# Compressed keys ahead of the queries, query sums by query, and one score matmul for two branches

### What is the reference?

```python
def nsa_shared_kv(x, c, gain, mod_w, mod_b, w_kv, cmp_pos, cmp_w1, cmp_w2, k_gain):
    h = modulate(x, gain, shift, scale)
    kv = (h @ w_kv).reshape(B, T, 6, N_KV, HEAD_DIM)       # six projections of 512 columns
    k_cmp = rms_norm(compress(kv[:, :, 0], 0), k_gain[0])  # blocks of 32 tokens, stride 16
    v_cmp = compress(kv[:, :, 1], 1)                       # gelu(flat @ cmp_w1[i]) @ cmp_w2[i]
    k_slc = rms_norm(kv[:, :, 2], k_gain[1]); v_slc = kv[:, :, 3]
    k_win = rms_norm(kv[:, :, 4], k_gain[2]); v_win = kv[:, :, 5]
...
def nsa_attention(h, kv, w_in, q_gain, w_o):
    proj = h @ w_in                                        # 2048 query columns, 48 gate columns
    q = rms_norm(proj[..., :2048].reshape(B, T, N_KV, GROUP, HEAD_DIM), q_gain)
    gates = jax.nn.sigmoid(proj[..., 2048:])
    # per head: scores = q k^T * HEAD_DIM**-0.5 - slope * distance, for cmp, slc and win keys,
    # three softmaxes, three weighted sums of values, merged by the gates
    return out @ w_o
```

### What does the change do?

The modulation pieces of `kv` are dealt out anew (0, 3, 4, 4, 4, 3 for the six chunks; before, 3 in each). The phase `cmp` stands ahead of all four query chunks, and `h_op` of the attention is made in its first step; PE waits for all 16 tiles before the first query chunk. The blocks are made one chunk earlier. The sums of the queries' squares come from 32 matmuls that have 128 squares as the stationary operand and one column of ones as the moving one, so the result already has a query on each partition; the two transposes and a copy are gone. The scores of the selected and the window keys come from one matmul.

```diff
+    "P4": "sssEsEsEsmmssEmm",
+    "F0": "sUssEsEsEsEss",
...
-                ("kvf", 0, "F3"), ("kvf", 1, "P3"), ("kvf", 2, "P3"), ("kvt", 3, "P3"), ("kvf", 4, "P3"),
+                ("kvf", 0, "F0"), ("kvf", 1, "P3"), ("kvf", 2, "P4"), ("kvt", 3, "P4"), ("kvf", 4, "P4"),
                 ("kvt", 5, "P3"))]))
-            phases.append(("q", [Chunk("q", 0, "F3", ("q", 0))]))
-            phases.append(("cmp", [Chunk("cmp", 0, "P0", ("cmp", 0))]))
-            phases.append(("q1", [Chunk("q", 1 + i, "P3", ("q", 0)) for i in range(3)]))
+            phases.append(("cmp", [Chunk("cmp", 0, "F0", ("cmp", 0))]))
+            phases.append(("q", [Chunk("q", i, "P3", ("q", 0)) for i in range(4)]))
...
-                "q": (SH1_1, SC1_1, False), "up10": (SH2_1, SC2_1, True)}
+                "cmp": (SH1_1, SC1_1, False), "up10": (SH2_1, SC2_1, True)}
...
-            act.activation(r_q, banks[0:16, 1, 0:T], ACT.Sqrt, scale=1.0 / HD, bias=eps[0:16, :]) \
+            act.activation(q_scale, banks[:, 1, 0:32], ACT.Sqrt, scale=1.0 / HD, bias=eps[:, :]) \
...
-            dve.reciprocal(r_q, r_q).then_inc(query_rms_inverted, 1)
-            dve.wait_ge(query_rms_inverted, 1)
-            dve.tensor_scalar(r_q, r_q, float(HD) ** -0.5, None, ALU.mult).then_inc(rms_inverted, 1)
+            dve.reciprocal(q_scale, q_scale).then_inc(query_rms_inverted, 1)
...
-            dve.wait_ge(query_rms_turned, 1)
-            dve.tensor_copy(q_scale, banks[:, 2, 0:32]).then_inc(keys_normed, 1)
+            dve.wait_ge(query_rms_inverted, 1)
+            dve.tensor_scalar(q_scale, q_scale, float(HD) ** -0.5, None, ALU.mult).then_inc(keys_normed, 1)
...
-                last = pe.matmul(banks[0:16, 1, 0:T], pick[:, NH - 1 - h:2 * NH - 1 - h],
-                                 squares[:, T * h:T * (h + 1)], start=(h == 0), stop=(h == NH - 1))
+                for qb in range(2):
+                    last = pe.matmul(banks[:, 1, 16 * qb + h:16 * qb + h + 1],
+                                     squares[:, T * h + P * qb:T * h + P * (qb + 1)], ones[:, 0:1], start=True,
+                                     stop=True, skip_group_check=True)
...
-            pe.wait_ge(rms_inverted, 3)
-            for qb in range(2):
-                last = pe.transpose(banks[:, 2, 16 * qb:16 * (qb + 1)], r_q[:, P * qb:P * (qb + 1)],
-                                    ident[0:16, 0:16])
-            last.then_inc(query_rms_turned, 1)
...
-                pe.matmul(banks[:, i % 2, 0:keys], query, k_slc[:, T * g:T * g + keys], start=True, stop=True,
-                          skip_group_check=True)
-                pe.matmul(banks[:, i % 2, T:T + keys], query, k_win[:, T * g:T * g + keys], start=True,
-                          stop=True, skip_group_check=True)
+                pe.matmul(banks[:, i % 2, :].rearrange("p (b k) -> p b k", b=2)[:, :, 0:keys], query,
+                          scratch[:, 4096:6144].rearrange("p (b k) -> p b k", b=2)[:, :, T * g:T * g + keys],
+                          start=True, stop=True, skip_group_check=True)
...
-                if e == 3 and name == "kv" and not first and cur.first.loc in (3, 4):
-                    i = cur.first.loc - 3
+                if e == 3 and name == "kv" and cur.first.loc in (2, 3):
+                    i = cur.first.loc - 2
...
-                if name == "kv" and not first and cur.first.loc in (3, 4):
-                    i = cur.first.loc - 3
+                if name == "kv" and cur.first.loc in (2, 3):
+                    i = cur.first.loc - 2
...
+                if name == "q" and u == 0:
+                    pe.wait_ge(h_ready, KT * (h_index("cmp") + 1))
```

More of the change, by code:

```diff
@@ L430, in build @@
         key_rms_spread = sem("key_rms_spread")
-        query_rms_turned = sem("query_rms_turned")
         keys_normed = sem("keys_normed")
@@ L528, in build @@
         r_k = area[0:16, 3584:3584 + T]
-        r_q = area[0:16, 3840:3840 + T]
         r_c = area[:, 4096:4096 + NB]
@@ L713, in attention_pe @@
             pe.matmul(banks[:, 5, 0:NB], ones[:, :], sq_c, start=True, stop=True).then_inc(square_sums, 1)
-            pe.wait_ge(zsum, BY_NAME["q1"][-1].n["zsum"] + 1)
+            pe.wait_ge(zsum, BY_NAME["q"][-1].n["zsum"] + 1)
             for h in range(NH):
@@ L1025, in evacuate @@
                     act.activation(squares[:, 4096:6144], scratch[:, 4096:6144], ACT.Square).then_inc(keys_squared, 1)
-                done_q = 0 if kind == "cmp" else prev.first.loc if kind == "q" and prev.first.loc else None
-                if e == 2 and done_q is not None:
+                if e == 2 and kind == "q":
                     act.wait_ge(zsum, prev.first.n["zsum"] + 1)
-                    o = TPC * T * done_q
+                    o = TPC * T * prev.first.loc
                     act.activation(squares[:, o:o + TPC * T], q_raw[:, o:o + TPC * T], ACT.Square) \
@@ L1172, in make_h @@
                 dve.wait_ge(mod_ready, ready)
-                if name == "q":
+                if name == "cmp":
                     dve.wait_ge(blk_lo, 2)
@@ L1399, in operand_wait @@
                     pe.wait_ge(blk_lo, 2)
-                if name in H_OF and name != "head":
+                if name == "q" and u == 0:
+                    pe.wait_ge(h_ready, KT * (h_index("cmp") + 1))
+                if name in H_OF and name not in ("head", "cmp"):
                     pe.wait_ge(h_ready, KT * h_index(name) + (2 * (u + 1) if u else 1))
@@ L1441, in step @@
                     last.then_inc(summed, 1)
-                operand = h_op if name in ("head", "sgu_v", "sgu_u0", "sgu_u1", "kv", "q", "q1", "gate") or \
+                operand = h_op if name in ("head", "sgu_v", "sgu_u0", "sgu_u1", "kv", "q", "gate") or \
                     name.startswith("up") else act_op
```

### Where does the old version spend its time?

One profiled execution on the slowest core, in us unless ns is written; L12 is line 12 of the kernel. 1 busy time (PEld: TensorE's weight loads), 2 busy tenths in 40 slices (PEclk: granted clock), 3 DMA queues, 4 the chain that ended last, 5 costly groups with the idle time before them and its releaser, 6 DMA issues.

```text
span 2587.6 us, 38557 instructions
## 1 busy us (share of the span) xinstructions
PE 2518.0 (97%) x14006; PEld 2170.7 (84%) x14006; DVE 2157.4 (83%) x2596; ACT 1251.6 (48%) x1654; POOL 384.0 (15%) x205
## 2 busy tenths in 40 slices
PE   7999999999999999999999999899999999999999
PEld 5778888887888888888888888688788888888887
DVE  7889898999999899988999877688989756765666
ACT  3436344535554355435544444573555435543553
POOL 0000210131120012001142300273112001200110
PEclk9999999999999999999999989899999999999999
DMA  9998688886878877787767877207677655555554
GB/s 373 380 358 330 246 339 330 328 329 259 301 279 318 328 281 285 298 334 294 276 245 279 321 266 292 113 2 299 258 289 277 239 183 194 183 190 195 180 179 147
DMA packets 94313, 685.49 MB, mean 265 GB/s; under 512 B 10466, under 2 KB 10466, under 8 KB 11234
## 3 DMA queue, kind: packets, MB, share of 16 engines
q1 hardware_dynamic: 93746, 681.27, 70.3%
q10 hardware_dynamic: 432, 2.38, 0.2%
HBM read 681.51 MB, written 2.10 MB: 264 GB/s over the span
## 4 chain that ended last, share of the span: by engine, by line
PE 82%; DVE 9%; DMA 4%; issue 2%; ACT 2%; POOL 0%; DVEq 0%; SPq 0%; ACTq 0%
PE banks L1526 48%; PE banks L1530 24%; DMA raw<-in_stream 4%; DVE raw L1113 3%; DVE w_lo L1097 3%; PE banks L1481 1%; PE banks L1484 1%; PE banks L1483 1%; ACT w_hi L929 1%; PE banks L786 1%; DVE temp L1181 1%; PE banks L750 1%; PE banks L1501 1%; PE banks L772 1%; PE banks L789 0%
## 5 line engine op out<-in xcount | busy, mean ns | idle before, releaser
L929 ACT ACTIVATE w_hi<-raw 128x1024 fp32r<-128x1024 f32 x841 | 875.5, 1055 | 990.2 <-PE banks L1530 559.4
L1097 DVE TENSOR_TENSOR w_lo<-raw,w_hi 128x1024 fp32r<-128x1024 f32 x841 | 1092.3, 1322 | 305.8 <-ACT w_hi L929 304.2
L1526 PE MATMUL banks<-h_op,w_hi 128*128 128x512 f32 x3808 | 1199.0, 396 | 5.2 <-DVE w_lo L1097 4.6
L1530 PEld LDWEIGHTS banks<-h_op,w_lo 128*128 128x128 f32 x3808 | 716.4, 188 | 169.5
L1530 PE MATMUL banks<-h_op,w_lo 128*128 128x256 f32 x3808 | 748.9, 278 | 0.0
L1526 PE MATMUL banks<-act_op,w_hi 128*128 128x512 f32 x2176 | 684.0, 396 | 0.6 <-DVE act_op L1258 0.3
L1526 PEld LDWEIGHTS banks<-h_op,w_hi 128*128 128x128 f32 x3808 | 581.1, 189 | 7.0 <-issue 4.0
L1113 DVE CUSTOM_DVE_ANT_0 raw<-raw,c_all 128x2048 f32<-128x2048 f32 x224 | 555.6, 2497 | 13.9 <-ACT c_all L903 9.6
L1530 PEld LDWEIGHTS banks<-act_op,w_lo 128*128 128x128 f32 x2176 | 408.8, 188 | 96.6
L1530 PE MATMUL banks<-act_op,w_lo 128*128 128x256 f32 x2176 | 427.5, 278 | 0.0
L1526 PEld LDWEIGHTS banks<-act_op,w_hi 128*128 128x128 f32 x2176 | 331.2, 189 | 1.6 <-DVE w_lo L1097 0.9
(11 more groups left out here) (162 smaller groups left out, 1406.9 us busy)
## 6 DMA issues: line engine op xcount, KB each, us to landing
raw<-in_stream SPq DMA_DIRECT2D x645, 1024.0 KB, 5.5
x_res<-in_x SPq DMA_DIRECT2D x1, 2048.0 KB, 8.0
out_x<-x_res SPq DMA_DIRECT2D x4, 512.0 KB, 4.8
mix_area<-in_w_s ACTq DMA_DIRECT2D x1, 1024.0 KB, 9.5
mix_area<-in_b_s ACTq DMA_DIRECT2D x1, 1024.0 KB, 14.0
small<-in_small SPq DMA_DIRECT2D x1, 682.0 KB, 16.5
attn_area<-in_pos ACTq DMA_DIRECT2D x1, 273.0 KB, 5.7
c_all<-in_c SPq DMA_DIRECT2D x1, 8.0 KB
```

The lines of the kernel that those rows point to most:

```text
L929: act.activation(w_hi[:, out, 0:n], raw[:, slot, half:half + n], ACT.Copy).then_inc(hi_ready, 1)
L1097: dve.tensor_tensor(w_lo[:, out, 0:n], raw[:, slot, half:half + n], w_hi[:, out, 0:n].bitcast(F32), ALU.subtract).then_inc(stream, 2 if ch ...
L1526: pe.matmul(banks[:, g + j, :], hi[:, k, P * j:P * (j + 1)], operand[:, kt, :], start=(kt == 0), stop=False, skip_group_check=True)
L1530: last = pe.matmul(banks[:, g + j, 0:T], lo[:, k, P * j:P * (j + 1)], operand[:, kt, 0:T], start=False, stop=(kt == last_kt), skip_group_c ...
```

### What were the times without the change?

| | before |
|---|---|
| median of 3 runs | 2592.25 us |
| the profiled execution's own time | 2589.38 us |
| its span | 2587.6 us |
| PE busy | 2518.0 us, 97% |
| DVE busy | 2157.4 us, 83% |
| ACT busy | 1251.6 us, 48% |
| POOL busy | 384.0 us, 15% |
| raw<-in_stream, issue to landing | 5.5 us in the median |

### What happened to the run time?

Change in run time: +0.33%.

| | before | after |
|---|---|---|
| median of the runs, us | 2592.25 (2590.16 to 2593.40, 7 runs) | 2600.74 (2596.91 to 2601.81, 7 runs) |
| ratio, 95% interval | | 1.0033 [1.0021, 1.0044] |
| profiled execution: own time / span, us | 2589.38 / 2587.6 | 2596.91 / 2595.2 |

The change makes the kernel 8.5 us slower; the interval is 5.4 to 11.4 us. The profiled execution of after is the quickest of its seven, so a second trace of each kernel was taken later (`a_again`: 2600.20 us, `b_again`: 2590.75 us), and the stages of the two kernels are compared over several traces.

What follows compares the result with a forecast made beforehand. PE was taken as the bound (82% of the chain, DVE 9%). Terms 4.2 + 2.0 - 3.1 + 6.5 - 0.3 = +9.3 us on 2589.38 gave 2598.7; 2.9 more for the median gave 2601.5 us, range 2587 to 2608.

Steps and rivals of the forecast that it cites:

- `kv`, chunk 0: With three modulation pieces fewer there, PE's 0.95 us wait before chunk 1 of `kv` goes: -0.95 us.
- The waits before chunks 3 and 4: In `kv`, POOL's remainder and a second modulation piece delay DVE: PE waits 3.4 us before chunk 3, 3.6 before chunk 4.
- `kv` with the clock: All of `kv`: +4.2 us from waits gone and added, plus +2.0 us for slower clock after the new waits.
- `cmp` and the queries: From the last value chunk through the queries: `cmp` follows at once, lasts 27.7 us, old waits go; -3.1 us in all.
- first rival: Clock follows idle time alone: `cmp` 23.2 us, sums near full clock, 2586.6 us in all, faster; chance 0.15.
- the sign that the prediction named for its first rival: Clock still 1.00 five microseconds into `cmp` would decide for the case that clock follows idle time alone.
- The query sums: Head of attention: sums fall to half clock, 11.3 us (+4.3), and L725 behind them 7.0 us (+2.2); +6.5 in all.
- The scores: Attention's merged score matmul: saves a little in 16 units with 128 keys, nothing with 256; -0.3 us.
- That DVE keeps its lead: Rival: no waits in `kv` chunks 2 to 4, -2.7 in place of +4.2, no slow clock there; 2592.6 us, chance 0.12.
- That the sums stay at full clock: Rival at the head of attention: the `kv` waits come, the sums keep full clock; +3.1, 2595.4 us, chance 0.13.
- a bound by transfers: Rival in `kv` chunks 2 to 4: late-freed slots make transfers the bound, 2 us more per chunk; 2607 us, chance 0.10.

Runs made afterwards that it cites:

- b_new_sums: The kernel before with only the new query sums put in; 2600.98 us against 2592.50 for before, ratio 1.0034.
- b_one_score: The kernel before with only the two score matmuls merged into one; 2594.05 us against 2593.17 for before, ratio 0.9999.

### Why was the prediction right?

The forecast of 2601.5 us met 2600.74, in the way it said. Step by step:

- **`kv`, chunk 0.** Its half no longer waits: right, the 0.95 us went. In other traces that wait is 1.51 (b_again), 1.58 (b_new_sums) and 2.05 (b_one_score), so the term varies by a microsecond.
- **The waits before chunks 3 and 4.** Predicted 3.4 and 3.6, measured 3.28 and 2.65 (again 3.27 and 2.63). The chain of held reduction, second piece and split stood in the trace row by row. In after, the second wait was shorter because PE was late itself: chunk 3 ran from 1431.88 to 1455.51 (1458.16 less 2.65), 23.6 us and not the 22.1 forecast. The prediction had said that a slow PE lets DVE catch up, but its 3.6 us did not count it.
- **`kv` with the clock.** Predicted +4.2 for the waits and +2.0 for the clock, measured +4.8 in K. By the idle and busy time of the seven traces that is +2.9 and +1.9. So the term that was too high is that of the waits: the second one came 0.95 us shorter, and the four traces with the old `kv` idle 3.4 us in the mean, not the 2.74 of the one that the prediction had. The clock term met its size, in part by luck. It rested on one chunk behind a wait of 2.12 us; in b_again the clock stayed at 1.00 behind the same wait, and in a_again it did so behind the wait of 3.27.
- **`cmp` and the queries.** Predicted 27.7 us for `cmp` and -3.1 in all. `cmp` took 28.27 us (1503.87 to 1532.14), and C fell by 2.7. Its sixth half came 18.0 us after the start, forecast 17.7, and this sets its length: a_again took 28.23 us although its clock was still 1.00 five microseconds into `cmp`, because PE then only waited longer inside it (3.07 us for the fourth half, and not 1.35). So the sign that the prediction named for its first rival does not decide it. The order alone gave -3.4 in its runs.
- **The query sums.** Predicted 11.3 and 7.0 us, +6.5 in all. Measured 10.89 and 7.19 in after, 12.27 and 7.19 in b_new_sums; H grew by 7.8 (7.3 over all fourteen traces), the runs say 8.3 (0.0032 by taking them back). The bounds were right (7.3 and 13.4), the choice between them a little low, because the clock fell sooner in some executions.
- **The scores.** Predicted -0.3, measured nothing.
- **The rivals.** That the clock follows idle time alone fell with the windows at 1506 and 1637: near 0.50, PE busy before and no gap that was not there before. It also contradicted itself: 1.53 us of idle time were to throw the clock, and waits near 3.5 us were too short to. That DVE keeps its lead fell with the two waits. That the sums stay at full clock fell too. Of a bound by transfers nothing was seen: the share of the DMA engines (the figure after the clock) was 0.83 and 0.84 over chunks 2 and 3 of after, below, and PE's waits end on DVE's splits:

```profile
1409.00:1431.00 22.00, 19.60 (x113) 16.91 (x112) 19.92 (x14) 10.52 (x10) 10.46 (x4) 1.00 0.83 307
1432.00:1455.00 23.00, 23.00 (x95) 18.83 (x96) 21.41 (x15) 7.07 (x7) 12.58 (x7) 0.93 0.84 315
```

The terms that were off, K by -1.4, C by +0.4, H by +1.3 and A, with the scores in it, by -0.6, nearly cancel. The mechanisms stood in the traces, but that the time came within 0.8 us of the forecast is luck: it is closer than its parts.

What stays open: why the clock falls at the end of attention in one execution and not in another with the same four waits of 0.78 to 0.98 us (only that it does is shown), and why the attention ahead of that stretch runs 2.8 us faster in the changed kernel.

### What carries over to other kernels?

Before exchanging a matmul for one that moves fewer columns, count its weight loads: in `cmp` and in the new sums, where loads filled PE's time, the clock fell to half within 1.3 to 6.3 us in the traces here, and with the new sums the spread behind them took 7.19 us and not 4.81. Where PE waits for DVE, look for POOL instructions that hold it, and do not put one of some 5 us beside the last DVE work that the next chunk needs: with a second modulation piece behind it, that cost 3.28 us ahead of chunk 3. And trace both kernels twice before explaining a stage that the change does not touch: 4 us of half clock came and went with the execution.

### What did the hardware show that I had not expected?

- The clock falls in stretches in which PE is 100% busy: in after to 0.50 in `cmp` and in the new sums, a little over 3 us after the thin matmuls began, with weight loads filling PEld (3.00 of 3.00 us in the sums).
- The hold of DVE by POOL works per instruction and either way: one remainder of 4.80 us holds a reduction for 6.43 us; cut in four, each reduction takes 3.31 us and POOL's total rises to 10.32. A plain split is held as well.
- Stage A of the kernel before took 194.77 us and 199.83 us in two executions whose own times differ by 1.4 us.
